# Row maxima by DMA, and rotary and recurrent scores on alternating halves of the array

## The diff under test

The running maxima go to DRAM once they are there, and come back broadcast to all partitions for all heads at once; the selector product is gone. Copies of the rotary queries and of the recurrent queries and keys, with their halves of the partitions swapped, are made by DMA, and every second token tile reads the copy, so that its product uses the other half of the array's rows. Within a head the three deep score products come first, then the four rotary ones, then the last deep one. Key and query projections alternate instead of running all keys first. Some buffers move, and with them the loads of the next layer norm's weights wait for the third head's recurrent values; the first feed-forward loads stand behind these in the DMA queue.

```diff
-QORDER = (3, 2, 0, 1)
+QORDER = (3, 1, 2, 0)
 QBANK = {3: (0, 0), 2: (1, 0), 0: (1, 3 * P), 1: (2, 0)}
-MBANK = {0: (4, 0), 1: (5, 0), 2: (7, 0), 3: (7, 2 * P)}
+MBANK = {0: (4, 0), 1: (5, 0), 2: (7, 0), 3: (5, 3 * P)}
...
+def other_rows(h):
+    return head_rows(h + 1)
...
+def rows_exchanged(sp, dst, src, sem):
+    for k in range(2):
+        sp.dma_start(dst[64 * k:64 * k + 64], src[64 * (1 - k):64 * (2 - k)]).then_inc(sem, 16)
...
     load("lw_in0", slot_view(m, a), wo[:, :, 0:512])
+    need("l_cm", 1)
+    sp.dma_start(cm_rows.rearrange("a (h s) -> (a h) s", h=MH), m.cm[0:XH, :]).then_inc(G["l_cm_out"], 16)
+    need("l_qT", 4)
+    rows_exchanged(sp, m.qps, m.qpT, G["l_qs"])
+    need("l_mqkr", 4)
+    need("l_pool", 2)
+    rows_exchanged(sp, m.mqs, m.mqT, G["l_ms_in"])
+    rows_exchanged(sp, m.mks, m.mkT, G["l_ms_in"])
+    need("l_cm_out", 16)
+    sp.dma_start(m.cmb.rearrange("p h s -> p (h s)"), cm_rows[0].partition_broadcast(P)).then_inc(G["l_cm_in"], 16)
     need("l_proj", 34)
     load("lw_in1", slot_view(m, b), wo[:, :, 512:1024])
+    need("l_pv2", 3)
     ln_rows(sp, m, G, A, 2 * l + 1)
...
     for h in range(MH):
-        group(26 + h, [(wkv[:, k, h, 0:MN], m.lT[:, 3 + k, :]) for k in range(2)],
-              banks[h % 2][:, :])
-    for h in range(MH):
-        group(30 + h, [(wq[:, k, h, 0:MN], m.lT[:, k, :]) for k in range(3)],
-              banks[h % 2][:, :])
+        keys(h)
+        queries(h)
...
     for h in range(MH):
-        need("l_wd", h)
-        pe.matmul(banks[6][:, :], m.sel[0:XH, h, :], m.cm[0:XH, :], start=True, stop=True)\
-          .then_inc(G["l_cmb"], 1)
-        for t in QORDER:
+        need("l_read", 30)
+        for t in (3, 2, 1):
             if h:
                 need(*(("l_hm", h - 1) if t == 3 else ("l_ptr", 3 * (h - 1) + QBANK[t][0])))
-            cs = slice(0, P * (t + 1))
-            pe.matmul(q_scores(banks, t), m.qnT[:, h, tile(t)], m.knT[:, h, cs], start=True, stop=False)
-            pe.matmul(q_scores(banks, t), m.qpT[head_rows(h), h // 2, tile(t)],
-                      m.lT[head_rows(h), 5, cs], start=False, stop=True).then_inc(G["l_s"], 1)
+            pe.matmul(q_scores(banks, t), m.qnT[:, h, tile(t)], m.knT[:, h, 0:P * (t + 1)], start=True, stop=False)
+        need("l_qs", 32)
+        for t in (3, 2, 1, 0):
+            rows, q = (head_rows(h), m.qpT) if t % 2 else (other_rows(h), m.qps)
+            ins = pe.matmul(q_scores(banks, t), q[rows, h // 2, tile(t)], m.lT[rows, 5, 0:P * (t + 1)],
+                            start=(t == 0), stop=(t > 0))
+            if t:
+                ins.then_inc(G["l_s"], 1)
+        pe.matmul(q_scores(banks, 0), m.qnT[:, h, tile(0)], m.knT[:, h, 0:P], start=False, stop=True)\
+          .then_inc(G["l_s"], 1)
         if h:
             weighted_values(h - 1)
         need("l_sd", h)
+        need("l_ms_in", 64)
         for st in range(T):
-            ins = pe.matmul(m_scores(banks, st), m.mkT[head_rows(h), h // 2, tile(st)],
-                            m.mqT[head_rows(h), h // 2, P * st:], start=True, stop=True)
-            if st != 2:
+            rows, k, q = (other_rows(h), m.mks, m.mqs) if st % 2 else (head_rows(h), m.mkT, m.mqT)
+            ins = pe.matmul(m_scores(banks, st), k[rows, h // 2, tile(st)], q[rows, h // 2, P * st:],
+                            start=True, stop=True)
+            if st in (0, 3):
                 ins.then_inc(G["l_ms"], 1)
...
-            need("l_cmb", h + 1)
+            need("l_cm_in", 16)
             need("l_sd", h)
             for st in range(T):
                 w = S - P * st
-                ins = dve.scalar_tensor_tensor(m.wt[:, sd_at(st):sd_at(st) + w], banks[6][:, P * st:],
+                ins = dve.scalar_tensor_tensor(m.wt[:, sd_at(st):sd_at(st) + w], m.cmb[:, h, P * st:],
                                                a[:, st, h:h + 1], m.wmask[:, 0:w], ALU.subtract, ALU.max)
```

More of the change, by code:

```diff
@@ L1664, in layer_memory @@
     m.qnT, m.knT = n(MH, S), n(MH, S)
+    m.nw_at = sp.at
     m.nw, m.nb = sp(D), sp(D)
@@ L1681, in layer_memory @@
     m.upto, m.ones = sp(P), sp(P)
-    m.band = sp(12, P)
-    m.sel = sp(MH, P)
+    at = sp.at
+    m.mqs, m.mks = sp(2, S), sp(2, S)
+    m.band = Space(arena, at)(12, P)
     m.slots_at = sp.at
@@ L1693, in layer_memory @@
     m.gmh = sp(XH * XD)
-    at = sp.at
     m.lT = sp(6, S)
-    m.sdx = [Space(arena, at + 1280 * i)(1280) for i in range(2)]
     m.kra, m.krb, m.krr = sp(T, 2, 32), sp(T, 2, 32), sp(T, 2 * RP)
@@ L1700, in layer_memory @@
     m.vt = sp(T, MH * MV)
+    m.qps = Space(arena, sp.at)(2, S)
     m.ra = [sp(4, 2, 32) for _ in range(2)]
@@ L1708, in layer_memory @@
     m.xq = sp(2, 3 + S)
+    m.cmb = Space(arena, sp.at)(MH, S)
     m.cv = sp(2, S)
@@ L1715, in layer_memory @@
     m.g = [sp(T, XH) for _ in range(12)]
-    m.cm = sp(S)
-    at = sp.at
-    m.yp = Space(arena, at)(2, S)
+    m.yp = Space(arena, sp.at)(2, S)
     m.wt = sp(NBLK * P)
+    m.cm = Space(arena, sp.at)(S)
+    m.sdx = [Space(arena, m.nw_at)(NBLK * P), sp(NBLK * P)]
     m.ssq, m.rs2, m.rs1 = sp(2, T), sp(2, T), sp(2, T)
@@ L1749 @@
     "l_pmix": 2, "l_conv": 2, "l_cT": 2, "l_mqk": 4, "l_mqkr": 4, "l_s": 16, "l_negm": 4,
-    "l_exp": 16, "l_sc": 4, "l_pt": 12, "l_ptr": 12, "l_pv": 4, "l_pvr": 4, "l_cmb": 4, "l_ms": 12,
+    "l_exp": 16, "l_sc": 4, "l_pt": 12, "l_ptr": 12, "l_pv": 4, "l_pvr": 4, "l_cm_out": 16, "l_cm_in": 16, "l_qs": 32, "l_ms_in": 64, "l_ms": 8,
     "l_wd": 4, "l_we": 4, "l_sd": 4, "l_pv2": 4, "l_hm": 4, "l_var": 4, "l_rs": 4,
@@ L1821, in later_constants @@
          "upto": (r <= c[:, :P]) * 1.0, "ones2": np.ones((P, P)),
-         "band": band_tables(), "sel": (r == c // P) * 1.0}
+         "band": band_tables()}
     return {k: np.ascontiguousarray(v, dtype=np.float32) for k, v in t.items()}
@@ L2009, in sp_tables, with sp_layer_mixer @@
                      (m.upto, c2[:, at["upto"]]), (m.ones, c2[:, at["ones2"]]),
-                     (m.band.rearrange("p a b -> p (a b)"), c2[:, at["band"]]),
-                     (m.sel.rearrange("p a b -> p (a b)"), c2[:, at["sel"]])):
+                     (m.band.rearrange("p a b -> p (a b)"), c2[:, at["band"]])):
         sp.dma_start(dst, src).then_inc(G["later_in"], 16)
-def sp_layer_mixer(sp, need, before, m, G, A, l):
+def rows_exchanged(sp, dst, src, sem):
+    for k in range(2):
+        sp.dma_start(dst[64 * k:64 * k + 64], src[64 * (1 - k):64 * (2 - k)]).then_inc(sem, 16)
+def sp_layer_mixer(sp, need, before, m, G, A, l, cm_rows):
     a, b, c = mixer_slots(l)
@@ L2118, in pe_layer_mixer @@
     values(1)
-    ln("later_in", 16 * 7 * (l + 1))
+    ln("later_in", 16 * 6 * (l + 1))
     need("l_logf", 1)
@@ L2187, in pe_layer_mixer, with keys, queries @@
         ins.then_inc(G["l_mqk"], 1)
+    def keys(h):
+        group(26 + 2 * h, [(wkv[:, k, h, 0:MN], m.lT[:, 3 + k, :]) for k in range(2)], banks[0][:, :])
+    def queries(h):
+        group(27 + 2 * h, [(wq[:, k, h, 0:MN], m.lT[:, k, :]) for k in range(3)], banks[1][:, :])
     for h in range(MH):
-        group(26 + h, [(wkv[:, k, h, 0:MN], m.lT[:, 3 + k, :]) for k in range(2)],
-              banks[h % 2][:, :])
-    for h in range(MH):
-        group(30 + h, [(wq[:, k, h, 0:MN], m.lT[:, k, :]) for k in range(3)],
-              banks[h % 2][:, :])
+        keys(h)
+        queries(h)
     def weighted_values(h):
@@ L2214, in pe_layer_mixer @@
     need("l_qT", 4)
-    need("l_read", 30)
     need("l_mqkr", 4)
     for h in range(MH):
-        need("l_wd", h)
-        pe.matmul(banks[6][:, :], m.sel[0:XH, h, :], m.cm[0:XH, :], start=True, stop=True)\
-          .then_inc(G["l_cmb"], 1)
-        for t in QORDER:
+        need("l_read", 30)
+        for t in (3, 2, 1):
             if h:
                 need(*(("l_hm", h - 1) if t == 3 else ("l_ptr", 3 * (h - 1) + QBANK[t][0])))
-            cs = slice(0, P * (t + 1))
-            pe.matmul(q_scores(banks, t), m.qnT[:, h, tile(t)], m.knT[:, h, cs], start=True, stop=False)
-            pe.matmul(q_scores(banks, t), m.qpT[head_rows(h), h // 2, tile(t)],
-                      m.lT[head_rows(h), 5, cs], start=False, stop=True).then_inc(G["l_s"], 1)
+            pe.matmul(q_scores(banks, t), m.qnT[:, h, tile(t)], m.knT[:, h, 0:P * (t + 1)], start=True, stop=False)
[8 more added lines that the diff above has]
+          .then_inc(G["l_s"], 1)
         if h:
@@ L2268, in pe_layer_mixer @@
     out(0, (3,), False, False)
-    need("l_wd", 4)
     out(1, (4, 5, 0, 1, 2, 3), True, False)
@@ L2338, in act_layer_mixer, with head_turned @@
         ln("n_h", T * 2 * l + t + 1)
+    def head_turned(n):
+        h, q = (n - 26) // 2, n % 2
+        need("l_proj", n + 1)
+        act.activation((m.qnT if q else m.knT)[:, h, :], banks[q][:, :], ACT.Copy)\
+           .then_inc(G["l_read"], 1)
     for n in range(26, 34):
-        need("l_proj", n + 1)
-        dst = m.knT[:, n - 26, :] if n < 30 else m.qnT[:, n - 30, :]
```

(24 more changed lines are left out.)

## The program it belongs to

```python
def mla(...):                      # 4 heads, causal softmax attention
    s = (jnp.einsum("bhqd,bhkd->bhqk", qn, k_nope_t)          # 128 wide per head
         + jnp.einsum("bhqd,bkd->bhqk", qp, k_pe))            # 64 wide, rotary, one key for all heads
    s = jnp.where(key_pos[None, :] <= q_pos[:, None], s, -jnp.inf)
    p = jax.nn.softmax(s, axis=-1)
    return jnp.einsum("bhqk,bhkd->bhqd", p, v_t)
...
def mlstm(...):                    # 4 heads of width 64, gated recurrence
    D = jnp.where(tri, b[..., :, None] - b[..., None, :] + li[..., None, :], -jnp.inf)
    m_t = jnp.maximum(inter, jnp.max(D, axis=-1))             # running row maximum
    sc = jnp.einsum("bhtd,bhsd->bhts", qc, kc) * jnp.exp(D - m_t[..., None])
    num = g[..., None] * jnp.einsum("bhtd,bhde->bhte", qc, Cm) + jnp.einsum("bhts,bhse->bhte", sc, vc)
    h = num / jnp.maximum(jnp.abs(den), jnp.exp(-m_t))[..., None]
...
for l in range(2):
    mix = concat(mla(...), multiscale_pool(...), mlstm(...)) @ w_out[l]
    h = layer_norm(ALPHA * h + mix)
    h = layer_norm(ALPHA * h + conv_glu_ffn(h))
```

## Where the time went without the edit

| what | before |
|---|---|
| time, median of 3 runs | 3240.25 us (3235.43 to 3241.46) |
| profiled execution, its span | 3240.1 us |
| TensorE busy, share of the span | 2896.4 us, 89% |
| VectorE busy | 1061.7 us, 33% |
| ScalarE busy | 489.7 us, 15% |
| GpSimd busy | 658.7 us, 20% |
| mean granted TensorE clock | 0.944 |

### Profiler output for the unedited kernel

The page is one execution under the profiler, slowest core; times in us unless marked ns, Lnnn a source line. Parts: engine busy times, 40 slices in busy tenths (PEclk is TensorE's granted clock), DMA queues, the critical chain, the costliest instruction groups (busy, mean ns, idle before and its releaser), DMA issues. The chain is left out here.

```text
span 3240.1 us, 32603 instructions
## 1 busy us (share of the span) xinstructions
PE 2896.4 (89%) x13350; PEld 1790.8 (55%) x13350; DVE 1061.7 (33%) x2334; ACT 489.7 (15%) x1116; POOL 658.7 (20%) x547
## 2 busy tenths in 40 slices
PE   8999999999976667767766799999999999999998
PEld 7888666545833323223333464568874655488853
DVE  2222222101331221222212322455554324265554
ACT  1222233210100000000000123211100223111100
POOL 1110023201100000000000120055537200265544
PEclk9999999999888888888888998999999998999999
DMA  4122121222589999999999712024220411132310
GB/s 163 59 72 72 61 77 52 72 72 70 204 355 427 428 427 427 427 428 428 427 428 427 272 54 91 1 78 136 92 111 0 131 39 65 52 111 91 103 60 26
DMA packets 134854, 576.64 MB, mean 178 GB/s; under 512 B 16051, under 2 KB 87219, under 8 KB 107443
## 3 DMA queue, kind: packets, MB, share of 16 engines
q1 hardware_dynamic: 134706, 574.56, 44.8%
HBM read 568.18 MB, written 4.26 MB: 177 GB/s over the span
## 5 line engine op out<-in xcount | busy, mean ns | idle before, releaser
L1270 PE MATMUL bank<-arena 128*32 128x512 f32 x2048 | 289.8, 728 | 247.4 <-DMA arena<-in_moe_w 246.8
L2721 PE MATMUL bank<-arena 128*128 128x256 f32 x2240 | 484.9, 378 | 0.0
L2721 PEld LDWEIGHTS bank<-arena 128*128 128x128 f32 x2240 | 424.1, 189 | 61.3 <-issue 1.0
L429 PE MATMUL bank<-arena 128*128 128x384 f32 x1280 | 432.1, 490 | 1.0 <-PEq L855 1.0
L429 PEld LDWEIGHTS bank<-arena 128*128 128x128 f32 x1280 | 298.0, 238 | 106.0 <-issue 6.3
L1270 PEld LDWEIGHTS bank<-arena 128*32 128x32 f32 x2048 | 80.4, 131 | 456.2 <-issue 455.3
L2855 POOL TENSOR_TENSOR arena<-arena 128x512 f32<-128x512 f32 x200 | 263.9, 1330 | 210.8 <-PE bank L2721 210.5
L2749 PE MATMUL bank<-arena 128*128 128x512 f32 x616 | 265.7, 592 | 1.5 <-DMA arena<-in_w_down 1.5
L2072 PE MATMUL bank<-arena 128*128 128x512 f32 (+3 forms) x736 | 252.8, 501 | 2.0 <-DMA arena<-in_w_in 2.0
L2749 PEld LDWEIGHTS bank<-arena 128*128 128x128 f32 x616 | 116.2, 189 | 148.4 <-issue 147.1
L3023 POOL MEMSET arena<- 128x1 f32 x1 | 0.1, 99 | 970.2 <-POOLq L1617 970.2
(11 more groups left out here) (333 smaller groups left out, 3161.5 us busy)
## 6 DMA issues: line engine op xcount, KB each, us to landing
arena<-in_moe_w SPq DMA_DIRECT2D x192, 2048.0 KB, 23.1
arena<-in_w_up SPq DMA_DIRECT2D x44, 1024.0 KB, 7.7
arena<-in_w_in SPq DMA_DIRECT2D x22, 1536.0 KB, 6.9
arena<-in_w_down SPq DMA_DIRECT2D x6, 2048.0 KB, 7.7
arena<-in_w_in SPq DMA_DIRECT2D x8, 1024.0 KB, 5.7
arena<-in_w_in SPq DMA_DIRECT2D x4, 2048.0 KB, 10.0
arena<-in_w_out SPq DMA_DIRECT2D x4, 2048.0 KB, 8.7
arena<-in_w_down SPq DMA_DIRECT2D x2, 2560.0 KB, 13.9
```

Source lines behind the costliest of these rows:

```text
L429: ins = pe.matmul(banks[s % 2][:, 0:CW], rows, w[:, k, :], start=(k == 0), stop=(k == KT - 1))
L1270: ins = pe.matmul(banks[pr][q:q + CAP, :], m.xt[:, k, c:c + CAP], up_view(m, slots[2 * e2 + up])[:, k, :], start=(k == 0), stop=(k == KT - 1))
L2721: ins = pe.matmul(out, weights[:, k, :], rows[:, k, :], start=(k == 0), stop=(k == KT // 2 - 1))
```

## Forecast, written ahead of the run

The prediction took TensorE to bound the layer mixers' head loop, at 15.11 us a head, with VectorE the next limit. Gains of some 13 us per layer, 26 us for two, led to 3216 us, range 3203 to 3233 us.

## Measured

Run time went down by 1.1%.

The changed kernel takes 3201.67 us, median of four runs (3200.26 to 3206.20), against 3239.89 us for the kernel before (3235.43 to 3241.46): a ratio of 0.9886, 95% interval 0.9872 to 0.9900. The profiled execution had a span of 3204.4 us, with a mean granted clock of 0.947 (0.944 before).

What follows compares the result with a forecast made beforehand.

Steps and rivals of the forecast that it cites:

- What leaves TensorE: Layer mixers' head loop: broadcast product, part of the rotary products and of the recurrent scores go, about 3.5 us a head.
- The broadcast product: TensorE's stream in each head of the layer mixers: this product goes, 1.05 us.
- the rotary group: Rotary products on alternating array halves: the 384-column one (0.84 us) and the 128-column one (about 0.4 us) vanish behind wider ones.
- the recurrent scores: Recurrent scores in each head: 2.35 us should come to about 1.5 us.
- The switches between weights of 128 and of 64 rows: Score products in each head: grouping by weight height may save some of the switching cost; no size given.
- The next limit: Head loop: VectorE becomes the limit, 9.8 us busy a head, its cycle near 12 us with stall and small waits.
- heads three and four: The two later heads of each layer: a gain of about 3 us each.
- the first head: First head of each layer: a gain of about 3 us.
- The DMA traffic: New DMA traffic hides behind the projections, over 16 us, postponed weight loads behind the output projection; nothing counted for either.
- The step that failed: Second head of each layer, partly at half clock: about 5 us gain, less a little for the clock staying low.
- The feared other side: Later heads: TensorE's waits bring half clock, 11.5 us of work lasts 23 us, time about 3255 us; slower 0.07.

## Looking back

### Why the prediction was too careful

The forecast was 3216 us with a range of 3203 to 3233 us; the kernel takes 3201.67 us, 38 us less than before instead of 24 us (the terms of the forecast add up to 26 us).

What leaves TensorE came out well in sum, less so term by term. The forecast took 3.5 us off a head. In place of 15.11 us TensorE is at work for about 11.77 - 0.56 = 11.2 us of a head, so it lost 3.9 us. The broadcast product was 1.05 us of that, as forecast. With all 64-row products of the changed kernel put back on the head's own half, the rotary group took 2.42 us instead of 1.56 us and the recurrent scores 2.42 us instead of 1.55 us, a later head 12.99 us and the kernel 3210.65 us: so the overlap is worth 0.86 us in the rotary group, where about 1.2 us was forecast, and 0.87 us in the recurrent scores, where 0.85 us was. The switches between weights of 128 and of 64 rows had no price of their own, and what is left of the 3.5 us for them is about 0.4 us; with the order of the products alone changed in the kernel before, a later head took 13.94 us, 1.17 us less. That the first miss takes back part of the second is luck. The Trainium skill, page "TensorEngine Tiling (Array Packing)", section "Key Properties", says that a change of tiling mode drains TensorE; the trace agrees in that switching takes time: deep products of 512, 384 and 256 columns took 2.52 us from start to next start (1.05 + 0.84 + 0.63) between 64-row products and take 2.13 us in a row (2019.29 to 2021.42 us).

The next limit was named well. VectorE's cycle was put near 12 us; heads three and four take 11.8 us, with TensorE waiting 0.54 to 0.65 us in each for VectorE's recurrent output. They gain 3.3 us each where 3 us was forecast, and the first head gains 3.0 and 2.4 us where 3 us was forecast.

The DMA traffic was rightly counted as nothing in the loops: TensorE's waits in them, in the trace of the changed kernel, are all for VectorE and ScalarE. With the first feed-forward load issued as early as before, the kernel took 3200.36 us (3193.85 to 3206.97 us), so its delay cost nothing that can be told from the noise.

The step that failed is the second head, sized at about 5 us of gain "less a little for the clock staying low as long in time". It gained 10.75 and 11.12 us (23.47 to 12.72 us, 23.09 to 11.97 us). Of the 40.7 us that the two head loops lost in the traces, 15.2 us are this: what the second heads gained beyond the 3.34 us of a third head. I had taken the length of the half-clock stretch as fixed. Before, TensorE paused 2.4 us in the first head of a layer, fell to 1.2 GHz and stayed there for 20.5 us; after, it pauses 3.5 us, falls as well, and is back at 2.4 GHz after 3.4 us, in both layers. **The main cause of the additional gain is this shorter stretch.** The 17.1 us less at half clock are worth some 8.5 us a layer (an estimate, half of them), near the 7.4 and 7.8 us that the second heads gained beyond a third head. That the stretch hung on the pause and cost the kernel before about 20 us is shown: with three products that nothing reads filling that pause, the clock did not fall in either layer, both second heads took 15.11 us, and the kernel 3219.84 us against 3240.19 us. Whether the idle time itself or the missing work of full height decides is not separated by that.

What shortened the stretch is the order of the products behind the pause; what else of the change helped is less sure. Before, the transposes that end the pause were followed by the four-row broadcast product and by deep products (weights of 128 rows) and rotary ones (64 rows) in turn; the clock came back only at the end of the run of weighted values, eight instructions of full height. After, three deep products follow the transposes directly. The table has every layer traced: the time at half clock, and the excess of the second head over a later one of its kernel, by their starts in TensorE's timeline.

| what stands behind the transposes | kernel | at half clock, us, by layer | excess of the second head, us, by layer |
|---|---|---|---|
| broadcast, then deep and rotary in turn | before | 20.5, 20.5 | 8.4, 8.0 |
| deep and rotary in turn, broadcast behind the first deep | before, broadcast moved | 20.5, 13.7 | 7.8, 1.1 |
| deep and rotary in turn, no broadcast | changed, with the order before (two traces) | 17.1, 0; 13.7, 3.4 | 6.4, -0.1; 6.3, 0.4 |
| deep and rotary in turn, no broadcast | changed, with the order before, all on the head's own half | 0, 3.4 | -0.1, 1.0 |
| broadcast, then three deep products | before, with the changed order | 6.8, 10.2 | 3.3, 3.6 |
| three deep products | changed | 3.4, 3.4 | 1.2, 0.4 |
| three deep products | changed, all on the head's own half | 3.4, 3.4 | 1.6, 1.6 |
| three deep products | changed, feed-forward load as early as before | 6.8, 6.8 | 1.6, 1.5 |

With the deep products grouped, no layer of four kernels was at half clock for more than 10.2 us; with them in turn, six of ten were for 13.7 us or more. (In the layer of 13.7 us with an excess of only 1.1 us, most of the half clock lay in the first head.) That the order alone shortens the stretch is shown: put into the kernel before, it cut the half clock from 20.5 us to 6.8 and 10.2 us, made the second heads 17.2 and 17.5 us, and the time 3217.96 us. It is not the only way to a short stretch: in turn but without the broadcast product, four of six layers had 3.4 us or none. That it is the missing broadcast product that helped there is argued, not shown: no run takes it out alone, as these kernels also keep the swapped copies with their DMA, the alternating projections and the later feed-forward load, and moving it behind the first deep product left 20.5 and 13.7 us. Both long stretches without it came on alternating halves, none with the products in turn on one half, which two layers cannot settle. Why the same kernel keeps the long stretch in one layer and not in the other stays open, and with it how the 15.2 us divide.

The feared other side, a clock that falls in every head because TensorE now waits in each, did not come: the pauses of 0.54 to 0.65 us left the granted clock at 1.00. (The clock of 0.56 that the forecast read as the first head's is that of a window from 2005 to 2015 us, most of which lies in the second head, from 2008.82 us on.) The Trainium skill, page "TensorE: Matmul & The Clock Gate", section "What's actually happening", says that "the default state is throttled, and activity releases the throttle"; the rows agree in that the clock came back while TensorE worked, but in the kernel before that took about 20 us of unbroken busy time, from 2006.43 to 2026.6 us.

### What to carry to other kernels

A stretch at half clock has no fixed length, here 3.4 to 20.5 us: look at what TensorE runs right behind the pause, and try products of the same weight height there in one run, ahead of those on fewer rows. When TensorE is busy throughout a stretch and its clock reads 0.50, price the stretch as time to win, and fill the pause ahead of it or regroup what follows. Products on half of the array's rows are worth pairing on opposite halves, up to the point where the chain through the other engines becomes the limit, here 11.8 us a head.

### What the runs showed that I had not expected

The clock can fall with hardly a pause: in the kernel before with the broadcast product moved behind the first deep one, it fell among the alternating scores of a first head, with 0.73 us of idle time ahead of them. And a pause does not always bring it down: in the changed kernel with deep and rotary products in turn again, TensorE paused 3.28 us in the second layer and the granted clock stayed at 1.00 in all windows around it.

The kernel with the broadcast moved ran from 3221.40 to 3240.91 us in ten runs, 19.5 us apart, which is about what filling the pause saved in two layers. That its executions differ in how many long stretches they have is possible, not shown: only one of them was traced, and time varies elsewhere too. In the traces of four kernels with the same code up to the loops, the first loop began between 1988.37 and 1994.88 us.
